# Bias columns at another place and in another bank, value biases with another load, three decay-row buffers

### Which function is being tuned?

```python
h = rmsnorm(x, g_pre_mix) * (1.0 + sc_a) + sh_a            # shift, scale, gate: c through w_mod
fq, fk, fv, fg, sq, sk, sv = split(h @ w_in)
log_f = log_sigmoid(fg + b_forget)
fox = forgetting_attention(fq, fk, fv, log_f)              # 8 heads, causal, logits + decay
swa = sliding_window_sink_attention(rope(sq), rope(sk), sv, sinks)   # 8 query heads, 2 kv heads
x = x + gt_a * rmsnorm(concat(fox, swa) @ w_out, g_post_mix)
h = rmsnorm(x, g_pre_mlp) * (1.0 + sc_m) + sh_m
x = x + gt_m * rmsnorm(square(relu(h @ w_up)) @ w_down, g_post_mlp)
```

### Which lines change?

The column is made one chunk before the end of the job in front (`Job.prep`, called when `left == 1`), in the projection bank that comes next (`peek_pj`), and no longer puts out queued evacuations first. Value biases are made from the first load of the weights (`v0_col`, `v_col(1, ...)`, and `pre` of `vpair`); the second loads (`vbias`) are gone. In heads 2 to 7 decay rows use three buffers and are loaded two tiles ahead. Filler work also runs in the first three steps of an attention stretch, and its rate per step is divided by 41.5 instead of 40 for most heads. A part of the third tile's statistics near the start is reordered, and one input load waits for another.

```diff
-    def col(out, slot_bufs, lhs):
-        F._late(1 << 30)
-        F._late(1 << 30)
-        bk = out or next_pj()
-        pe([mm(bk(0, 1), lhs(k), ...
+    def peek_pj():
+        return banks[PJ[pj[0] % 2]]
+    def col(bk, slot_bufs, lhs, c=0):
+        pe([mm(bk(c, c + 1), lhs(k), ...
     def sw_bias(i, b):
-        bk = fm_col(b, banks[SF[St.sb % 3]])
+        bk = fm_col(b)                       # out or peek_pj()
...
+    class Job:
+        def __init__(self, gen, n=0, pre=None): ...
+        def prep(self):
+            if self.pre:
+                self.pre()
+                self.pre = None
+    def stripe(i, ev, bias):
+        w = []
+        def pre():
+            w.append(R1.acq(("A", i)))
+            bias(R1.bufs[w[0]])
+        def gen():
+            for t in range(NT):
+                yield from g_fm(w[0], t, ev(t), t == NT - 1)
+        return Job(gen(), 16, pre)
...
-    def vbias(p):
-        s = [R1.acq(("A", I_V + 2 * p)), R1.acq(("A", I_V + 2 * p + 1))]
-        v_col(p, s)
-        R1.rel(s[0])
-        R1.rel(s[1])
-        yield 2
...
     def _one(self):
             while self.main:
+                j = self.main[0]
+                j.prep()
...
+                j.left -= 1
+                if j.left == 1:
+                    nj = self.main[1] if len(self.main) > 1 else self.upnext
+                    if nj:
+                        nj.prep()
...
-    x_load(3)
+    x_load(3, extra=[P.last_dma.get("xa3")])
...
+    def v0_col():
+        v_col(0, sv0, banks[6])
+        for x in sv0:
+            R1.rel(x)
-    seq = [fg_bias, ...
+    seq = [v0_col, lambda: v_col(1, sv2, banks[3]), fg_bias, ...
...
     def cf_load(h, j):
-        i = St.cf % 2
+        i = St.cf % len(cfs)                 # cfs: cfb0, cfb1; from head 2 on also qrot
     def qk(st):
-            nj = (h, j + 1) if j + 1 < NT else (h + 1, 0)
-            if nj[0] < 8 and nj not in ((2, 0),):
-                cf_load(*nj)
+            n = 4 * h + j
+            for m in range(n, n + len(cfs)):
+                if m // 4 < 8 and (m < 8 or h >= 2) and (m // 4, m % 4) not in cf_slot:
+                    cf_load(m // 4, m % 4)
...
     def fox(segs, after=None):
+        def fw(i):
+            h = L[i][0]
+            pos = i % 40
+            return seg[h][2] / (40 - seg[h][3] + LA / 2) / 2 if pos >= seg[h][3] else 0
+        push(hs[0])
         for i in range(LA):
             begin(i)
+            F.fill(fw(i))
             expo(L[i])
...
-        + [(h, lambda h=h: [qk_(h + 1)] + ([vbias(h - 3)] if h < 5 else []), 128, 0) for h in range(3, 7)]
+        + [(h, lambda h=h: [qk_(h + 1)], 128, 0) for h in range(3, 7)]
```

More of the change, by code:

```diff
@@ L583, in g_v @@
                 yield 4
-    def col(out, slot_bufs, lhs):
-        F._late(1 << 30)
-        F._late(1 << 30)
-        bk = out or next_pj()
-        pe([mm(bk(0, 1), lhs(k), shb(slice(k, k + 1)), k == 0, k == KC - 1) for k in range(KC)], slot_bufs + [shb()], [bk()])
+    def peek_pj():
+        return banks[PJ[pj[0] % 2]]
+    def col(bk, slot_bufs, lhs, c=0):
+        pe([mm(bk(c, c + 1), lhs(k), shb(slice(k, k + 1)), k == 0, k == KC - 1) for k in range(KC)], slot_bufs + [shb()], [bk()])
         return bk
     def fm_col(b, out=None):
-        return col(out, [b()], lambda k: b(slice(k * 128, k * 128 + 128)))
+        return col(out or peek_pj(), [b()], lambda k: b(slice(k * 128, k * 128 + 128)))
     def ev_q(h):
@@ L639, in ev_rope @@
         return mk
[L641 to L648, removed]
-        for hh in range(2):
-            bk = col(None, [R1.bufs[x]() for x in s],
-                     lambda k: R1.bufs[s[k // 8]](slice((k % 8) * 256 + hh * 128, (k % 8) * 256 + hh * 128 + 128)))
-            cp(bvb(slice(2 * p + hh, 2 * p + hh + 1)), bk(0, 1))
@@ L654, in vpair, with __init__ @@
[L654 to L659, removed]
-    def vbias(p):
-        s = [R1.acq(("A", I_V + 2 * p)), R1.acq(("A", I_V + 2 * p + 1))]
-        v_col(p, s)
-        R1.rel(s[0])
-        R1.rel(s[1])
-        yield 2
-    def svpair():
[L669 to L678, removed]
+    class Job:
+        def __init__(self, gen, n=0, pre=None):
+            self.gen = gen
+            self.left = n
+            self.pre = pre
+        def prep(self):
+            if self.pre:
+                self.pre()
+                self.pre = None
@@ new lines, in stripe, with v_col @@
+    def stripe(i, ev, bias):
[7 more added lines that the diff above has]
+        return Job(gen(), 16, pre)
+    def v_col(p, s, bk):
+        for hh in range(2):
+            col(bk, [R1.bufs[x]() for x in s],
+                lambda k: R1.bufs[s[k // 8]](slice((k % 8) * 256 + hh * 128, (k % 8) * 256 + hh * 128 + 128)), hh)
+        cp(bvb(slice(2 * p, 2 * p + 2)), bk(0, 2))
@@ new lines, in vpair, with pre, gen @@
+    def vpair(i, dst, add=None):
+        w = []
+        def pre():
+            w.extend([R1.acq(("A", i)), R1.acq(("A", i + 1))])
+            if add is None:
+                v_col((i - I_V) // 2, w, peek_pj())
+                return
+            bk = peek_pj()
+            pe([mm(bk(0, 256), shb(slice(k, k + 1)).re(shb.h[:, k:k + 1].broadcast_to([128, 128])),
+                   R1.bufs[w[k // 8]](slice((k % 8) * 256, (k % 8) * 256 + 256)), k == 0, k == KC - 1) for k in range(KC)],
+               [R1.bufs[x]() for x in w] + [shb()], [bk()])
+            cp(add(), bk(0, 256))
+        def gen():
+            for bp in range(8):
+                yield from g_v(w, bp, dst, bp == 7, add)
+        return Job(gen(), 32, pre)
@@ L681, in mods @@
+    def svpair():
+        return vpair(I_SV, vts, bsv)
     def mods(g, pend):
@@ L696, in __init__ @@
             self.credit = 0.0
+            self.upnext = None
         def _late(self, n):
@@ L704, in _one @@
             while self.main:
+                j = self.main[0]
+                j.prep()
                 try:
-                    v = next(self.main[0])
+                    v = next(j.gen)
                 except StopIteration:
@@ L925, in program @@
     for n, f in enumerate((q1([0]), q1([1]), k1(sk1, [0]), k1(sk1, [1]))):
[L926 to L929, removed]
         n_sq(2, n)
-    n_stat(2, 2)
-    n_stat(2, 3)
+        for i, _ in enumerate(f):
+            if n == 3 and i == 1:
+                n_stat(2, 2)
+        if n in (1, 2):
+            n_stat(2, n - 1)
+        if n == 3:
+            n_stat(2, 3)
     n_rstd(2)
@@ L958, in program, with v2 @@
     wave_out(NT - 1)
-    for x in [sk0] + sv0:
-        R1.rel(x)
+    R1.rel(sk0)
     F.every = 4
-    F.main = [q1([2, 3]), k1(sk1, [2, 3]), vpair(I_V + 2, vY)]
+    sv2 = []
+    def v2():
+        sv2.extend([R1.acq(("A", I_V + 2)), R1.acq(("A", I_V + 3))])
+        for bp in range(8):
+            yield from g_v(sv2, bp, vY, bp == 7)
+    def v0_col():
+        v_col(0, sv0, banks[6])
+        for x in sv0:
+            R1.rel(x)
+    F.main = [Job(q1([2, 3])), Job(k1(sk1, [2, 3])), Job(v2())]
     for _ in range(30):
@@ L966, in program @@
     F.drain_side()
-    seq = [fg_bias, lambda: fg_post(0), lambda: fg_post(1), lambda: q_bias(0, qh[0], banks[3]), lambda: fg_post(2),
+    seq = [v0_col, lambda: v_col(1, sv2, banks[3]), fg_bias, lambda: fg_post(0), lambda: fg_post(1), lambda: q_bias(0, qh[0], banks[3]), lambda: fg_post(2),
            lambda: q_bias(1, qh[1], banks[4]), lambda: fg_post(3)]
@@ L983, in program @@
     cf_slot = {}
+    cfs = list(cfb)
     def cf_load(h, j):
-        i = St.cf % 2
+        i = St.cf % len(cfs)
         St.cf += 1
-        cf_slot[(h, j)] = cfb[i]
-        dma("sp", cfb[i](), dram(T["crow"][h:h + 1, j * TS:j * TS + TS].broadcast_to([128, TS]), "crow", j), f"cf{i}")
+        cf_slot[(h, j)] = cfs[i]
+        dma("sp", cfs[i](), dram(T["crow"][h:h + 1, j * TS:j * TS + TS].broadcast_to([128, TS]), "crow", j), f"cf{i}")
     def fox_list(h):
@@ L996, in qk @@
         if kb == 0:
-            if (h, j) not in cf_slot:
-                cf_load(h, j)
-            nj = (h, j + 1) if j + 1 < NT else (h + 1, 0)
-            if nj[0] < 8 and nj not in ((2, 0),):
-                cf_load(*nj)
+            n = 4 * h + j
+            for m in range(n, n + len(cfs)):
+                if m // 4 < 8 and (m < 8 or h >= 2) and (m // 4, m % 4) not in cf_slot:
+                    cf_load(m // 4, m % 4)
         bk = banks[SF[St.sb % 3]]
@@ L1044, in program, with fox @@
     done = {}
-    def fox(segs):
+    def fox(segs, after=None):
         L = [st for sg in segs for st in fox_list(sg[0])]
@@ L1057, in begin, with push @@
             qk(L[i])
+        jobs = {sg[0]: sg[1]() for sg in segs if sg[0] < 7}
+        hs = [sg[0] for sg in segs]
+        def push(h):
+            F.main += jobs[h] if h in jobs else seg[h][1]()
+            nx = hs[hs.index(h) + 1:]
+            F.upnext = jobs[nx[0]][0] if nx and nx[0] in jobs else after
+        def fw(i):
[3 more added lines that the diff above has]
+        push(hs[0])
         for i in range(LA):
             begin(i)
```

(36 more changed lines are left out.)

### What did one profiled run look like?

The page is one execution under the profiler, slowest core; times in us unless marked ns, Lnnn a source line. Parts: engine busy times, 40 slices in busy tenths (PEclk is TensorE's granted clock), DMA queues, the critical chain, the costliest instruction groups (busy, mean ns, idle before and its releaser), DMA issues.

```text
span 3024.7 us, 39292 instructions; the slowest of 8 cores (3013.9 to 3024.7 us)
## 1 busy us (share of the span) xinstructions
PE 2862.8 (95%) x15020; PEld 1397.2 (46%) x15292; DVE 943.4 (31%) x1514; ACT 776.7 (26%) x1276; POOL 452.5 (15%) x601
## 2 busy tenths in 40 slices
PE   3899999999898899999999999999999999999997
PEld 1466434565343444444444444444444444444446
DVE  1434554455454377541111000000233111111005
ACT  2213443655455255431111000000211000111212
POOL 1010000000001266410000111111100000000222
PEclk9999999999999999999999999999999999999999
DMA  9976555334537233554444555555688544445744
GB/s 215 214 129 104 91 99 95 65 64 74 97 71 130 70 126 140 144 102 76 77 76 77 91 91 98 98 96 92 155 192 192 103 76 76 77 76 104 157 81 147
DMA packets 107608, 328.05 MB, mean 108 GB/s; under 512 B 11648, under 2 KB 28288, under 8 KB 101024
## 3 DMA queue, kind: packets, MB, share of 16 engines
q0 software_dynamic: 58896, 214.07, 43.0%
q1 hardware_dynamic: 48528, 111.46, 10.6%
HBM read 497.52 MB, written 42.01 MB: 178 GB/s over the span
## 4 chain that ended last, share of the span: by engine, by line
PE 84%; DMA 5%; DVE 3%; ACT 3%; issue 3%; POOL 2%; DVEq 0%; ACTq 0%; POOLq 0%; SPq 0%
PE bank L396 84%; DMA rmod<-wMA 3%; POOL acc L416 2%; DVE bank L416 1%; ACT Pb L413 1%; DMA cfb<-crow 1%; DMA ring<-wMB 1%; ACT sq L413 1%; DMA rsh<-wMB 1%; ACT rr L413 0%; ACT acc L413 0%; DVE sq L421 0%; ACT qrot L413 0%; DVE bank L421 0%; DVE Y L416 0%
## 5 line engine op out<-in xcount | busy, mean ns | idle before, releaser
L396 PE MATMUL bank<-mix,rung 128*128 128x512 bf16 x4013 | 880.5, 379 | 4.4
L396 PE MATMUL bank<-a,rung 128*128 128x512 bf16 (+1 forms) x4020 | 854.4, 372 | 4.7 <-DMA rung<-wD 0.7
L396 PEld LDWEIGHTS bank<-mix,rung 128*128 128x128 bf16 x4096 | 400.8, 98 | 484.3 <-issue 1.7
L396 PEld LDWEIGHTS bank<-a,rung 128*128 128x128 bf16 x4096 | 400.7, 98 | 457.5 <-issue 1.0
L396 PE MATMUL bank<-hT,ring 128*128 128x512 bf16 x1492 | 397.0, 388 | 7.0 <-DVE bank L416 1.3
L413 ACT ACTIVATE a<-bank 128x512 bf16<-128x512 f32 x256 | 152.9, 597 | 914.4 <-DVE bank L427 913.4
L427 DVE TENSOR_SCALAR bank<-bank 128x512 f32<-128x512 f32 x256 | 166.1, 695 | 647.1 <-PE bank L396 647.1
L413 ACT ACTIVATE Pb<-bank,Ctok 128x512 bf16<-128x512 f32 (+1 forms) x320 | 193.6, 624 | 290.8 <-DVE bank L416 288.7
L396 PE MATMUL bank<-mix,WO 128*128 128x512 bf16 x1001 | 233.5, 384 | 15.3 <-ACT sq L413 12.9
L416 POOL TENSOR_TENSOR acc<-acc,sq 128x512 f32<-128x512 f32 x172 | 216.0, 1268 | 194.8 <-ACT sq L413 189.5
L416 DVE TENSOR_TENSOR bank<-bank,cfb 128x512 f32<-128x512 f32 (+1 forms) x320 | 191.0, 615 | 144.3 <-PE bank L396 134.9
(11 more groups left out here) (144 smaller groups left out, 1716.5 us busy)
## 6 DMA issues: line engine op xcount, KB each, us to landing
rung<-wU POOLq DMA_DIRECT2D x128, 512.0 KB, 5.2
rung<-wD POOLq DMA_DIRECT2D x124, 512.0 KB, 5.2
ring<-wMB POOLq DMA_DIRECT2D x64, 512.0 KB, 6.6
ring<-wA POOLq DMA_DIRECT2D x38, 512.0 KB, 6.1
Y<-xP SPq DMA_DIRECT2D x16, 1024.0 KB, 5.8
x1s<-Y SPq DMA_DIRECT2D x16, 1024.0 KB, 3.8
xstA<-xP SPq DMA_DIRECT2D x8, 1024.0 KB, 17.0
rmod<-wMA POOLq DMA_DIRECT2D x16, 512.0 KB, 21.6
```

What stands on the lines that cost most here:

```text
L396: ins = e.matmul(o, lhsT=l, rhs=rh, start=st, stop=sp)
```

### How long did it take before?

| What | Value |
|---|---|
| median of 3 runs | 3026.72 us (3024.18 to 3516.14) |
| profiled execution, its own time | 3026.2 us |
| span of the profiled core (slowest, core 6) | 3024.7 us |
| spans of the 8 cores | 3013.9 to 3024.7 us |
| TensorE busy | 2862.8 us, 95% of the span |
| VectorE, ScalarE, GpSimd busy | 31%, 26%, 15% |
| chain that ended last | TensorE 84%, DMA 5%, VectorE 3%, ScalarE 3%, issue 3% |
| granted TensorE clock, mean | 0.985 (core 6) |
| TensorE idle from 232 to 630 us | 398.00 − 374.06 = 23.9 us |
| TensorE idle from 630 to 950 us | 320.00 − 289.87 = 30.1 us |

### What happened to the run time?

Change in run time: -1.5%.

The changed kernel takes 2981.72 us (median of 4 runs, 2977.81 to 3469.78), the kernel before 3026.80 us in the same comparison. The ratio is 0.9849, 95% interval 0.9829 to 0.9868: 1.5% faster, some 45 us, where 20 us were forecast. A fifth execution took 2979.5 us.

A forecast was written before the change was run, and what follows sets the result against it. The prediction took TensorE, 95% busy, to bound the kernel. It summed 16 + 5 + 2 = 23 us of waits won, gave back 3 us, and forecast 3026.7 − 20 = 3007 us, range 2990 to 3023 us.

The forecast's parts named there:

- 3 us for new ones: Projection bank: new waits on it, 3 us given back from the 23 us sum.
- 16 us behind bias copies and rotary evacuations: Logit banks: 13 of 15.2 us behind rotary bias copies, 2.4 us behind the value bias, 1 of 2.1 us behind rotary evacuation.
- 7 us in heads 2 to 7: Heads 2 to 7: 5 us of waits for the exponential and 2 us behind modulation weights won.
- The sum is 16 + 5 + 2 = 23 us: TensorE's waits: 16 us behind biases and rotary evacuation, 5 us for the exponential, 2 us behind modulation weights.
- 14 us for them and their neighbours: Rotary stripes: 13 of 15.2 us behind bias copies and 1 of 2.1 us behind the rotary evacuation counted as won.
- holds a logit bank until VectorE has copied it: Rotary stripes: the next `qk` needing the bias column's bank waits; seven such waits cost 15.2 us.
- Filler at the starts and decay rows together: Heads 2 to 7: filler between first steps and earlier decay rows win 5 of 13.4 us of waits for the exponential.
- The four spared loads: Ring: four fewer 512 KB loads may spare half of 5.1 us behind modulation weights, 2 us.
- The slower side: Projection tile: late copies stall some 20 columns by 1.5 to 2 us each, about 3038 us; over 2% slower: chance 0.01.

### Why was the prediction too small?

The direction was right, and the sum of the waits nearly so; the price of a wait was wrong. The forecast was a sum of waits alone, 23 us less 3 us for new ones. Measured were 45 us.

**The waits.** The sum counted 16 us behind bias copies and rotary evacuations and 7 us in heads 2 to 7. On core 1 TensorE's waits fell from 19.3 to 5.6 us in heads 0 and 1, from 3.3 to 1.2 us in the sliding window, and from 25.7 to 18.3 us in heads 2 to 7: 23.2 us, new waits already counted. That the sum fits is partly luck: in heads 2 to 7 the waits for the exponential and for modulation weights fell from 20.1 to 8.1 us, 12 us where 7 were forecast, while the other waits there grew from 5.6 to 10.2 us. Idle time elsewhere, which the sum did not have, fell by another 3.6 us: 26.8 us of idling in all on core 1.

**The clock, left out.** This is the step that failed: "The sum is 16 + 5 + 2 = 23 us" priced each wait at its own length, and held the matmuls' time fixed because no matmul was taken away. TensorE's busy time fell as well, by 17.0 us, from 2873.6 to 2856.5 us for the same 15292 matmuls on core 1, because the half-clock stretches behind the waits went with them (granted clock 0.97 to 0.99 in heads 0 and 1, 0.96 to 1.00 in heads 2 to 7). That idling was the cause was shown by filling in heads 0 and 1: with the rotary columns made late and behind the flush again, they took 297.8 us on core 1; with TensorE kept at work in the five longest of those waits by matmuls of zeros, 289.1 us, with the copies still behind the flush, and the other matmuls back at 267.3 us from 276.8 us. Heads 2 to 7 were not filled; there the matmuls were slower again in each of three put-backs that brought waits (TensorE busy for 284.8 to 290.3 us on core 1, against 280.1 us). The profile before had it in sight, as a granted clock under 1 in the stages where the waits lay.

**The main cause.** TensorE stands idle for less time and so keeps its full clock for more of it: 26.8 and 17.0 of the 43.8 us on core 1. The largest part is the rotary bias column, no longer copied behind a flushed evacuation. With these columns alone put back the kernel took 3000.6 us in one execution, against 2981 us: 20 us, where the sum had 14 us for them and their neighbours. Heads 0 and 1 took 24 us longer so, 4 us more than the whole change won in them, so the put-back overstates what the columns cost before; their exact share stays open. In the trace before, VectorE idled 2.09 us for ScalarE, worked 2.1 us on the flushed rotary tile, and then made the copy of 0.15 us that TensorE stood waiting for.

**The bank.** The prediction named three things at once, the other bank, the earlier column and the missing flush, and gave as the reason for the wait that the column "holds a logit bank until VectorE has copied it". With the logit bank alone put back the kernel took 2981.0 us, no more than with the projection bank. The late copy made the wait; the bank only passed it on. Whether the early column or the missing flush does it alone was not taken apart.

**Starts, decay rows and loads.** What was forecast for them is less than they cost when put back. Filler at the starts and decay rows together were given 5 us; without the filler at the starts the kernel took 2991.0 us (10 us more; heads 0 and 1 alone took 3 to 9 us more), with two decay rows one tile ahead 2985.6 us (5 us more). The four spared loads were given 2 us; with the second loads put back it took 2994.5 us (13 us more), for a wait of 4.33 us for modulation weights, behind the loads, and one of 3.12 us for a query bias that the separate job kept from being made early, with half clock behind both. These costs can't be added up as shares of the 16.8 us won in heads 2 to 7: with the second loads alone put back, that stage took 310.7 to 318.8 us, against 312.6 to 317.3 us before the change and 298.8 to 301.6 us after it.

**The slower side.** The copies in a projection bank were feared to stall some 20 tiles by 1.5 to 2 us each. On core 1 of the changed kernel, all waits for the rotary bias copies in heads 0 and 1 are 0.4 us; the only long one of its kind, 2.6 us for the value bias in heads 2 to 7, belongs to a job that has none in front of it to be prepared in.

### What carries over to other kernels?

Where TensorE is near its limit, a wait of some 2 us can cost more than its length: look at the granted clock behind it, and price both; here 26.8 us of idling took 17.0 us of slower matmuls with them. A small result that others wait for (here a copy of 0.15 us) should not be queued behind a flush of large work on an engine that works its queue in order, as VectorE did here; issue it early, in the middle of steady work, and first ask what stands ahead of it in its queue before giving it another buffer.

### What did the runs show of the hardware?

Not each wait was followed by half clock, and length alone did not decide. In the kernel before, core 1, a wait of 2.02 us that ended at 377.57 and one of 1.99 us that ended at 419.94 were followed by a mean granted clock of 1.00 and 0.67. The windows behind them (before):

```profile
377.50:383.00 5.50, 5.43 (x30) 2.52 (x30) 3.53 (x6) 2.64 (x6) 0.00 (x0) 1.00 0.83 133
419.90:425.00 5.10, 5.06 (x16) 1.96 (x17) 2.39 (x4) 3.47 (x7) 0.00 (x0) 0.67 0.56 109
```

One and the same wait of the kernel after, 1.61 us at the start of the output projection, was followed by full clock on core 1 and by half clock on core 5 (four matmuls of 512 columns in 1.02 and in 1.87 us):

```profile
907.65 0.32 PE L396 MATMUL bank<-qT,kT 128*128 128x384 bf16 x1 [1.61 <-ACT Pb L413]
908.07 1.02 PE L396 MATMUL bank<-mix,WO 128*128 128x512 bf16 x4
...
912.79 0.48 PE L396 MATMUL bank<-qT,kT 128*128 128x384 bf16 x1 [1.61 <-ACT Pb L413]
913.42 1.87 PE L396 MATMUL bank<-mix,WO 128*128 128x512 bf16 x4
```

So the price of one wait can't be read from its length; that of a stage can be read from its granted clock. Matmuls of zero weights kept the clock up as well as useful ones did: 0.99 in the filled stage, 0.96 in the same stage without filling.
